# Expert matrices in chunks of 1024 columns, and rounding moved to ScalarE, in a two-layer hybrid decoder on Trainium2

## The chip, the cores and the metric

The kernel runs on one core of a Trainium2 (trn2) chip. The metric is device microseconds of one execution, lower is better; runs are compared by their median. Names of engines: PE (TensorE, matmuls), ACT (ScalarE), DVE (VectorE), POOL (GpSimd), SP (SyncE, which issues the transfers).

## The reference

256 tokens of 1024 features go through two layers. Each has a mixer of four head groups and a cross-attention; the first layer ends in a dense SwiGLU (width 2816), the second in eight SwiGLU experts of width 3584, two for each token. A last RMSNorm follows. Only the experts are touched by the change:

```python
def moe_swiglu(h, router, w1, w3, w2):
    logits = (h @ router).astype(F32)
    top_v, top_i = lax.top_k(logits, TOP_K)
    gates = jax.nn.softmax(top_v, axis=-1)
    dense_gate = jnp.sum(jax.nn.one_hot(top_i, N_EXPERTS, dtype=F32) * gates[..., None], axis=-2)
    y = jnp.zeros(h.shape, F32)
    for e in range(N_EXPERTS):
        y = y + swiglu(h, w1[e], w3[e], w2[e]).astype(F32) * dense_gate[..., e:e + 1]
    return y.astype(h.dtype)
```

with `swiglu(h, w1, w3, w2) = (silu(h @ w1) * (h @ w3)) @ w2`, all in float32.

## The kernel before

The weights of the experts are 352 MB, and each is read once in this run. A matmul in the format fp32r is fast but rounds its inputs, so each weight tile is split: ACT rounds it (`w_hi`, line 764), DVE subtracts what was rounded from the tile in place (`ring_lo`, line 1240), and PE multiplies with both parts (line 1715).

**Jobs.** A job is one expert with at most 128 of its tokens. On the device the tokens are ranked per expert. An expert with more than 64 tokens (and always the first) is a *full* job; the others are *small* jobs of at most 64 tokens. A loop over the full jobs comes first, then one over the small ones. In a full job PE makes three products for each weight tile: x_hi w_hi, x_hi w_lo, x_lo w_hi. In a small job the tokens' rounded part stands in columns 0 to 63 of the stationary operand and the rest in 64 to 127 (`xg_both`), so two products do: w_lo and w_hi.

**Units, slots, pieces.** A job's weights are 21 units of 2 MB (2.097 million bytes): `NCH` = 7 chunks of 512 hidden columns, each with a unit of the first matrix, one of the third and one of the second. The order (`JOB_UNITS`) is (1,0), (3,0), then for c from 1: (1,c), (3,c), (2,c-1), and (2,6) at the end. SP loads unit after unit into a ring of seven slots as PE frees them (`job_loads`, line 428); a unit of the first or third matrix is 1024 rows of 2 KB, one of the second 512 rows of 4 KB. Each unit is cut into pieces (`CUTS`), the first two units into three of 1024, 1024 and 2048 columns of the tile, all others into two of 2048: 44 pieces, in the same order on ACT, DVE and PE. There are `NB` = 4 buffers for `w_hi`: ACT may round piece i once PE has started piece i-3 (`piece_free`); DVE follows ACT (`hi_ready`), PE follows DVE (`lo_ready`).

**What stands between the pieces.** The order is written out by hand: before piece i each engine does what is due there (`after(unit)` = last piece of the unit + `LEAD` = 3).
- Full job, ACT: silu of the first matrix's rows (`first_rows`, line 732) at after(1,c); the rounding of the turned activations (`transposed`, line 718) one piece behind after(1,c+1), for the last chunk at the last piece. DVE: silu times third rows (line 1221) at after(3,c), and the difference `at_lo` (line 1089). PE transposes the activations (`transpose_act`, line 1722) behind the next chunk's first matrix.
- Small job: ACT copies both matrices' rows to SBUF (lines 737 and 759), PE folds the two halves of the rows together while it turns them (line 1727, eight matmuls, 16 records in the trace), ACT takes the silu (line 741), and DVE makes three chained steps in `small_act` (line 1204): product, rounding copy, difference.

```python
dve.wait_ge(S["j_s"], cn[c])
dve.tensor_tensor(s_act, v3(s_sil, 0, 256, 4), v3(ps[4], 256, 512, 4), mult).then_inc(S["j_m"], 1)
dve.wait_ge(S["j_m"], cn[c])
dve.tensor_copy(at_hi[:, :, 0:SMALL], s_act).then_inc(S["j_th"], 1)
dve.wait_ge(S["j_th"], cn[c])
dve.tensor_tensor(at_hi[:, :, SMALL:P], s_act, at_hi[:, :, 0:SMALL], sub).then_inc(S["j_t"], 1)
```

- The products of chunk c go to PSUM bank 2(c mod 2) for the first matrix and the next bank for the third, so two chunks have banks of their own. Turned activations use bank 4, the outputs of the second matrix banks 6 and 7.
- Once a job, PE combines the job before (line 1669: eight matmuls with the one-hot matrix `hotT`), DVE adds the result to `h` (line 1093), copies the gate column and the slot matrix, and makes the next job's slot matrix by four comparisons (line 1067). At the end of a job PE transposes the slot matrix (line 1750) and gathers the next job's tokens (line 1659), ACT rounds them (line 706), DVE subtracts (line 1080).

Ahead of the expert stage the final norm's gain vector is loaded into a tile of its own.

## Time and profile before

| | |
|---|---|
| Median of 3 runs | 1572.08 us (1569.6 to 1574.46) |
| Profiled execution | 1573.55 us |
| its span, first to last instruction | 1571.5 us |
| Busy: PE / DVE / ACT / POOL | 1457.9 / 1131.2 / 912.0 / 51.8 us |
| Mean granted clock of PE | 0.975 |
| Moved by DMA | 433.45 MB, 276 GB/s over the span |
| Time between gathers, small jobs | 111.2 us |

The profiled execution lies 1.5 us above the median. The page gives busy time by engine and by group of instructions; a matmul's end is modelled, so PE's busy time doesn't say by itself that PE sets the pace. For that the stretches, the chain of what ended last and the waits are read. In a timeline line the columns are start (us from the span's start), duration in us, engine, line, operation, output <- inputs, form and count; the bracket is the idle time of the engine before it and what ended it. Instructions without a wait overlap by some hundredths of a microsecond, so distances of starts are used rather than durations.

### The profile page before, as it was taken

The page shows a single profiled execution, that of the slowest core. Times are in us where ns is not written, and L with a number is a line of the kernel's source. Part 1 is how long each engine was busy: PE and PEld are TensorE (multiplying, and loading weights), DVE is VectorE, ACT ScalarE, POOL GpSimd, SP SyncE. Part 2 cuts the span into 40 slices and gives each one's busy share as a digit, 9 for nine tenths or more (in the row PEclk, how much of TensorE's full clock was granted, in tenths as well). Part 3 has the DMA queues.
Part 4 walks back from the last instruction along what each step waited for, and adds up shares of the span by engine and source line. Part 5 has one row for each costly group of instructions (what it writes and reads, how often), then busy time and mean ns, then how long its engine had stood idle before and what let it go on. Part 6 is the DMA issues. An engine that isn't in the chain of part 4 may idle for free.

```text
span 1571.5 us, 19090 instructions
## 1 busy us (share of the span) xinstructions
PE 1457.9 (93%) x7242; PEld 1148.2 (73%) x7242; DVE 1131.2 (72%) x1214; ACT 912.0 (58%) x891; POOL 51.8 (3%) x64
## 2 busy tenths in 40 slices
PE   5999979999899997899999999999899899899897
PEld 4776669999777665788788776767677677677675
DVE  1615245555351525888888899999999999999997
ACT  2222244444222222767677688788787887887885
POOL 0130000000023000000000000000000000000000
PEclk9999979999999997999999999999999999999998
DMA  8532613551742064699799999999999999999991
GB/s 300 176 107 80 211 57 124 199 180 62 243 136 101 27 225 177 216 370 368 276 362 362 330 380 396 392 393 396 393 396 393 395 393 395 394 394 394 394 397 46
DMA packets 190708, 433.45 MB, mean 276 GB/s; under 512 B 5678, under 2 KB 30276, under 8 KB 190660
## 3 DMA queue, kind: packets, MB, share of 16 engines
q1 hardware_dynamic: 190468, 432.25, 74.8%
q8 instruction: 33, 0.54, 0.1%
q0 software_dynamic: 192, 0.53, 0.1%
q14 instruction: 15, 0.12, 0.0%
HBM read 431.71 MB, written 1.05 MB: 275 GB/s over the span
## 4 chain that ended last, share of the span: by engine, by line
PE 64%; DVE 18%; issue 11%; ACT 5%; DMA 1%; SPq 0%; DVEq 0%; ACTq 0%; PEldq 0%
PE bank L1715 25%; PE bank L1311 12%; DVE ring_lo L1240 11%; PE bank L1288 7%; PE bank L1293 5%; PE bank L1569 4%; ACT w_hi L764 3%; PE bank L1727 3%; PE bank L1659 2%; PE bank L1278 2%; PE bank L1609 1%; DVE h L1098 1%; PE bank L1464 1%; DVE y_lo L1087 1%; ACT r L661 0%
## 5 line engine op out<-in xcount | busy, mean ns | idle before, releaser
L1240 DVE TENSOR_TENSOR ring_lo<-ring,w_hi 128x2048 fp32r<-128x2048 f32 (+1 forms) x352 | 753.7, 2188 | 46.6 <-ACT w_hi L764 46.0
L764 ACT ACTIVATE w_hi<-ring 128x2048 fp32r<-128x2048 f32 (+1 forms) x352 | 627.3, 1833 | 30.9 <-PE bank L1715 30.8
L1715 PE MATMUL bank<-w_hi,xg 128*128 128x512 f32 x1120 | 413.2, 397 | 8.7 <-DVE ring_lo L1240 8.7
L1715 PE MATMUL bank<-ring_lo,xg 128*128 128x512 f32 x896 | 367.1, 410 | 26.4 <-DVE ring_lo L1240 23.2
L1715 PEld LDWEIGHTS bank<-w_hi,xg 128*128 128x128 f32 x1120 | 212.7, 190 | 53.7 <-DVE ring_lo L1240 10.4
L1715 PEld LDWEIGHTS bank<-ring_lo,xg 128*128 128x128 f32 x896 | 169.1, 189 | 101.0 <-DVE ring_lo L1240 68.8
L1715 PE MATMUL bank<-ring_lo,at_hi 128*128 128x512 f32 x448 | 184.0, 411 | 20.7 <-DVE at_hi L1211 16.1
L1715 PE MATMUL bank<-w_hi,at_hi 128*128 128x512 f32 x448 | 176.5, 394 | 0.0
L1715 PEld LDWEIGHTS bank<-ring_lo,at_hi 128*128 128x128 f32 x448 | 84.0, 187 | 67.5 <-issue 31.4
L1038 DVE TENSOR_TENSOR wf_lo<-ring,wf_hi 128x1024 fp32r<-128x1024 f32 x66 | 80.5, 1223 | 62.2 <-ACT wf_hi L677 62.2
L677 ACT ACTIVATE wf_hi<-ring 128x1024 fp32r<-128x1024 f32 x66 | 69.6, 1058 | 72.6 <-PE bank L1311 71.1
L1288 PE MATMUL bank<-xnT,ring 128*128 128x256 f32 (+2 forms) x448 | 102.7, 389 | 3.5 <-DVE xnT L806 2.9
L1311 PE MATMUL bank<-x_hi,wf_hi 128*128 128x256 f32 x352 | 100.8, 286 | 4.6 <-DVE x_lo L1051 4.6
L1311 PE MATMUL bank<-x_hi,wf_lo 128*128 128x256 f32 x352 | 100.9, 287 | 0.0
L1311 PE MATMUL bank<-x_lo,wf_hi 128*128 128x256 f32 x352 | 99.7, 283 | 0.0
L1288 PEld LDWEIGHTS bank<-xnT,ring 128*128 128x128 f32 (+2 forms) x448 | 80.8, 183 | 23.0 <-DVE xnT L806 3.4
L1715 PEld LDWEIGHTS bank<-w_hi,at_hi 128*128 128x128 f32 x448 | 84.3, 188 | 16.0
L1727 PEld LDWEIGHTS bank<-diag,memT 128*128 128x128 f32 x672 | 81.4, 191 | 3.5
L1727 PE MATMUL bank<-diag,memT 128*128 128x64 f32 x672 | 79.5, 271 | 0.0
L1293 PE MATMUL bank<-ring,xnT 128*128 128x256 f32 (+2 forms) x320 | 77.9, 398 | 0.0
L1311 PEld LDWEIGHTS bank<-x_hi,wf_hi 128*128 128x128 f32 x352 | 67.3, 191 | 5.7 <-issue 4.8
L1293 PEld LDWEIGHTS bank<-ring,xnT 128*128 128x128 f32 x320 | 55.8, 190 | 21.0 <-issue 16.0
(319 smaller groups left out, 1476.2 us busy)
## 6 DMA issues: line engine op xcount, KB each, us to landing
ring<-in_moe_w SPq DMA_DIRECT2D x168, 2048.0 KB, 13.0
ring<-in_ffn_w SPq DMA_DIRECT2D x18, 1536.0 KB, 6.7
ring<-in_w_in SPq DMA_DIRECT2D x6, 2048.0 KB, 15.1
ring<-in_w_out SPq DMA_DIRECT2D x8, 1024.0 KB, 4.9
ring<-in_ffn_w SPq DMA_DIRECT2D x3, 2048.0 KB, 7.6
ring<-in_w_in SPq DMA_DIRECT2D x4, 1024.0 KB, 16.1
ring<-in_xa_wkv SPq DMA_DIRECT2D x2, 2048.0 KB, 12.8
ring<-in_w_in SPq DMA_DIRECT2D x2, 1184.0 KB, 5.6
```

Of the source, the lines that this page charges most:

```text
L677: act.activation(as_piece(w, ffn_buf(wf_hi, i)), weights, ACT.Copy).then_inc(S["hi_ready"], 1)
L764: act.activation(w_hi[:, i % NB, 0:cols.stop - cols.start], ring[:, slot_of(u), cols], ACT.Copy)\
L1038: dve.tensor_tensor(as_piece(w, ffn_buf(wf_lo, i)), weights, as_piece(w, ffn_buf(wf_hi, i)), sub)\
L1240: dve.tensor_tensor(ring_lo[slot_of(u)][:, cols], ring[:, slot_of(u), cols], w_hi[:, i % NB, 0:cols.stop - cols.start], sub).then_inc(S["l ...
L1278: i = mm(xT(kt, bank0)[:, P * t:P * t + P], src[:, t, P * kt:P * kt + P], diag[:, t, :], start=True, stop=True)
L1288: i = mm(dst, w[:, k, :], src[:, k, :], start=k == 0, stop=k == KT - 1)
L1293: i = mm(dst, src[:, k, P * t:P * t + P], w[:, k, :], start=k == 0, stop=k == KT - 1)
L1311: ins = mm(dst, x, y, start=opens and n % 3 == 0, stop=closes and n % 3 == 2)
L1569: i = mm(ps[2 * t + half][:, :], mixT[:, 2 * m + k, P * t:P * t + P], w[:, k, 512 * half:512 * half + 512], start=i4 == 0 and k == 0, stop ...
L1659: i = mm(ps[2 + kt // 4][:, P * (kt % 4):P * (kt % 4) + P], xr[:, t, P * kt:P * kt + P], hot[:, t, :], start=t == 0, stop=t == TT - 1)
L1715: ins = mm(dst, st_, mv, start=opens, stop=closes, skip_group_check=small)
L1727: i = mm(ps[4][:, 256 * x + SMALL * f:256 * x + SMALL * f + SMALL], s_rows[x][:, P * f:P * f + P], fold, start=True, stop=True)
```

## The change

Chunks are now 1024 columns wide, three of them and one of 512 (`CHUNKS` = 2, 2, 2, 1), and a chunk has as many units of each matrix as it has halves of 512. A unit of the first or third matrix is then 512 rows of 4 KB (half of the matrix's rows), and there are still 21 units and 44 pieces. The first two units, which are cut into three pieces, are now both of the first matrix. The first matrix's products go to banks 0 and 1, the third's to 2 and 3, one chunk at a time, so PE waits for ACT's reading of the first rows (`j_s`) before the next chunk. All steps between the pieces do both halves of a chunk. Their places: rows of the first matrix are read four pieces behind the unit's last piece, turned activations four or five behind, for the last chunk two pieces before the job's end; PE turns the last chunk between the two second-matrix units of the chunk before. In small jobs ACT now rounds the turned activations (`turned_hi`) and DVE makes product and difference in two places. `WHOLE` is empty, so that no tile is left unsplit. The final gain vector is loaded into a ring slot after the last job's loads.

```diff
-NCH = FE // FC
+CHUNKS = (2, 2, 2, 1)
+NCH = len(CHUNKS)
+CHUNK0 = tuple(FC * sum(CHUNKS[:d]) for d in range(NCH))
...
-LEAD = 3
-JOB_UNITS = [(1, 0), (3, 0)] + [x for c in range(1, NCH) for x in ((1, c), (3, c), (2, c - 1))] + [(2, NCH - 1)]
+def job_units():
+    def of(w, d):
+        return [(w, d, part) for part in range(CHUNKS[d])]
+    units = of(1, 0) + of(3, 0)
+    for d in range(1, NCH):
+        units += of(1, d) + of(3, d) + of(2, d - 1)
+    return units + of(2, NCH - 1)
+JOB_UNITS = job_units()
...
+WHOLE = ()
...
-def after(unit):
-    return LAST[UNIT_OF[unit]] + LEAD
-def job_cols(i):
+def last_piece(w, d):
+    return LAST[UNIT_OF[w, d, CHUNKS[d] - 1]]
+def rows1_at(d, small):
+    return last_piece(1, d) + (4 if small else NB)
+def rows3_at(d, small):
+    return min(last_piece(3, d) + (3 if small else NB), JOB_PIECES - 4)
+def turned_at(d, small):
+    return JOB_PIECES - 2 if d == NCH - 1 else last_piece(1, d + 1) + (4 if small else NB + 1)
+def job_cols(i, small):
     u, lo, hi = CUTS[i]
-    return u, slice(lo, hi)
+    return u, slice(3072 if small and JOB_UNITS[u] in WHOLE and lo == 2048 else lo, hi)
...
-                for u, (w, c) in enumerate(JOB_UNITS):
+                for u, (w, d, part) in enumerate(JOB_UNITS):
                     slot = ring[:, slot_of(u), :]
                     sp.wait_ge(slot_free[slot_of(u)], 1)
                     sp.wait_ge(slot_free[slot_of(u)], turns[u // RING])
+                    width = CHUNKS[d] * FC
                     if w == 2:
-                        dst, src = v3(slot, 0, 4096, 4), A["moe_w2"][0, ex, FC * c:FC * c + FC, :]
+                        r0 = CHUNK0[d] + FC * part
+                        dst, src = v3(slot, 0, 4096, 4), A["moe_w2"][0, ex, r0:r0 + FC, :]
                     else:
-                        dst, src = v3(slot, 0, 4096, KT), A[f"moe_w{w}"][0, ex, :, FC * c:FC * c + FC]
+                        rows = 4096 // width * P
+                        dst = v3(slot, 0, 4096, 4096 // width)
+                        src = A[f"moe_w{w}"][0, ex, rows * part:rows * part + rows, CHUNK0[d]:CHUNK0[d] + width]
...
+            sp.wait_ge(slot_free[slot_of(0)], 1)
+            sp.wait_ge(slot_free[slot_of(0)], sp.snap(job_turns(n_jobs)[0]))
+            sp.dma_start(fnorm, A["final_norm"].rearrange("(e d) -> e d", e=1).broadcast_to([P, D]))\
+              .then_inc(arrived[slot_of(0)], 16)
...
+                def rows1(d):
+                    act.wait_ge(S["j_h1"], cn[d])
+                    if d and not small:
+                        act.wait_ge(S["j_a"], cn[d - 1])
+                    for x in halves(d):
+                        i = act.activation(j_sil[:, FC * x:FC * x + FC], ps[x][:, :], ACT.Copy if small else ACT.Silu)
+                    i.then_inc(S["j_s"], 1)
+                def small_rows3(d):
+                    act.wait_ge(S["j_h3"], cn[d])
+                    for x in halves(d):
+                        i = act.activation(s_rows[1][:, FC * x:FC * x + FC], ps[2 + x][:, :], ACT.Copy)
+                    i.then_inc(S["j_a"], 1)
+                def small_silu(d):
+                    act.wait_ge(S["j_tps"], cn[d])
+                    for x in halves(d):
+                        i = act.activation(s_sil[x], ps[4 + x][:, 0:256], ACT.Silu)
+                    i.then_inc(S["j_hid"], 1)
+                def turned_hi(d):
+                    act.wait_ge(S["j_m" if small else "j_tps"], cn[d])
+                    for x in halves(d):
+                        if small:
+                            i = act.activation(at_hi[:, 4 * x:4 * x + 4, 0:SMALL], s_act[x], ACT.Copy)
+                        else:
+                            i = act.activation(at_hi[:, 4 * x:4 * x + 4, :], v3(ps[4 + x], 0, 512, 4), ACT.Copy)
+                    i.then_inc(S["j_th"], 1)
                 for i in range(JOB_PIECES):
                     if i == NB - 1:
                         for half in range(2):
                             yrow_out(j, half)
-                    for c in range(NCH):
-                        last = i == JOB_PIECES - 1 if c == NCH - 1 else i == after((1, c + 1)) + 1
-                        if not small and i == after((1, c)):
-                            first_rows(c)
-                        if last and small:
-                            small_silu(c)
-                        elif last:
-                            transposed(cn[c])
-                        if small and i == after((1, c)) + 1:
-                            first_rows(c)
-                        if small and i == after((3, c)):
-                            act.wait_ge(S["j_h3"], cn[c])
-                            act.activation(s_rows[1], ps[2 * (c % 2) + 1][:, :], ACT.Copy).then_inc(S["j_a"], 1)
-                    u, cols = job_cols(i)
+                    for d in range(NCH):
+                        if small and i == turned_at(d, True):
+                            small_silu(d)
+                        if i == turned_at(d, small) + small:
+                            turned_hi(d)
+                    for d in range(NCH):
+                        if i == rows1_at(d, small):
+                            rows1(d)
+                        if small and i == rows3_at(d, True):
+                            small_rows3(d)
+                    u, cols = job_cols(i, small)
...
+                def rows3(d):
+                    dve.wait_ge(S["j_s"], cn[d])
+                    dve.wait_ge(S["j_h3"], cn[d])
+                    for x in halves(d):
+                        cs = slice(FC * x, FC * x + FC)
+                        i = dve.tensor_tensor(j_act[:, cs], j_sil[:, cs], ps[2 + x][:, :], mult)
+                    i.then_inc(S["j_a"], 1)
+                    dve.sem_inc(S["j_m"], 1)
+                    dve.sem_inc(S["j_hid"], 1)
+                def small_hidden(d):
+                    dve.wait_ge(S["j_hid"], cn[d])
+                    for x in halves(d):
+                        i = dve.tensor_tensor(s_act[x], v3(s_sil[x], 0, 256, 4), v3(ps[4 + x], 256, 512, 4), mult)
+                    i.then_inc(S["j_m"], 1)
+                def turned_lo(d):
+                    dve.wait_ge(S["j_th"], cn[d])
+                    for x in halves(d):
+                        fs = slice(4 * x, 4 * x + 4)
+                        if small:
+                            i = dve.tensor_tensor(at_hi[:, fs, SMALL:P], s_act[x], at_hi[:, fs, 0:SMALL], sub)
+                        else:
+                            i = dve.tensor_tensor(at_lo[:, fs, :], v3(ps[4 + x], 0, 512, 4), at_hi[:, fs, :], sub)
+                    i.then_inc(S["j_t"], 1)
                 for i in range(JOB_PIECES):
                     if i == NB - 1:
                         for half in range(2):
                             yrow_out(j, half)
-                    for c in range(NCH):
-                        if not small and i == after((3, c)):
-                            dve.wait_ge(S["j_s"], cn[c])
-                            dve.wait_ge(S["j_h3"], cn[c])
-                            dve.tensor_tensor(j_act, j_sil[c % 2], ps[2 * (c % 2) + 1][:, :], mult).then_inc(S["j_a"], 1)
-                            dve.sem_inc(S["j_m"], 1)
-                        last = i == JOB_PIECES - 1 if c == NCH - 1 else i == after((1, c + 1)) + 1
-                        if last and small:
-                            small_act(c)
-                        elif last:
-                            transposed(cn[c])
+                    for d in range(NCH):
+                        if not small and i == rows3_at(d, False):
+                            rows3(d)
+                        if small and i == turned_at(d, True):
+                            small_hidden(d)
+                        if i == turned_at(d, small) + small:
+                            turned_lo(d)
...
+                                half, k = at // FC % CHUNKS[d], 4 * part + at // (CHUNKS[d] * FC)
+                                dst, opens, closes = ps[w - 1 + half], k == 0, k == KT - 1
                                 xh, xl = (xg_both if small else xg_hi)[:, k, :], xg_lo[:, k, :]
...
+                def rows_of(w, d):
+                    for part in range(CHUNKS[d]):
+                        ins = products(w, d, part)
+                    ins.then_inc(S[f"j_h{w}"], 1)
+                def turn(d):
+                    pe.wait_ge(S["j_a"], cn[d])
+                    for x in range(CHUNKS[d]):
                         for f in range(4):
-                            i = pe.transpose(ps[4][:, P * f:P * f + P], j_act[:, P * f:P * f + P], ident)
+                            rows = slice(FC * x + P * f, FC * x + P * f + P)
+                            if small:
+                                for w3 in range(2):
+                                    c0 = 256 * w3 + SMALL * f
+                                    i = mm(ps[4 + x][:, c0:c0 + SMALL], s_rows[w3][:, rows], fold, start=True, stop=True)
+                            else:
+                                i = pe.transpose(ps[4 + x][:, P * f:P * f + P], j_act[:, rows], ident)
                     i.then_inc(S["j_tps"], 1)
                 pe.wait_ge(S["j_gl"], j1)
-                products(1, 0).then_inc(S["j_h1"], 1)
-                products(3, 0).then_inc(S["j_h3"], 1)
+                rows_of(1, 0)
+                rows_of(3, 0)
                 combine(j)
-                for c in range(1, NCH):
-                    products(1, c).then_inc(S["j_h1"], 1)
-                    if c == 1:
+                for d in range(1, NCH):
+                    pe.wait_ge(S["j_s"], cn[d - 1])
+                    rows_of(1, d)
+                    if d == 1:
                         pe.wait_ge(S["j_cv"], j * 2 + 1)
-                    transpose_act(c - 1)
-                    products(3, c).then_inc(S["j_h3"], 1)
-                    pe.wait_ge(S["j_t"], cn[c - 1])
-                    if c == 1:
+                    turn(d - 1)
+                    rows_of(3, d)
+                    pe.wait_ge(S["j_t"], cn[d - 1])
+                    if d == 1:
                         pe.wait_ge(S["j_cv"], j * 2 + 2)
-                    products(2, c - 1)
-                transpose_act(NCH - 1)
+                    products(2, d - 1, 0)
+                    if d == NCH - 1:
+                        turn(d)
+                    products(2, d - 1, 1)
                 for t in range(TT):
                     i = pe.transpose(ps[5][:, P * t:P * t + P], hot_now[:, t, :], ident)
                 i.then_inc(S["j_gtps"], 1)
                 gather(j2)
                 pe.wait_ge(S["j_t"], cn[NCH - 1])
-                products(2, NCH - 1).then_inc(S["j_yps"], 1)
+                products(2, NCH - 1, 0).then_inc(S["j_yps"], 1)
```

## Rows read from the trace of the kernel before

**Rows 1.** Page, costliest group: line, engine, tiles, count, busy us, mean ns, idle before.

```profile
L1240 DVE TENSOR_TENSOR ring_lo<-ring,w_hi 128x2048 fp32r<-128x2048 f32 (+1 forms) x352 | 753.7, 2188 | 46.6 <-ACT w_hi L764 46.0
```

**Rows 2.** Stretches (full, small job): PE, PEld, DVE, ACT, POOL; clock; DMA; GB/s.

```profile
765.00:896.00 131.00, 128.98 (x578) 104.16 (x578) 110.07 (x76) 89.41 (x65) 0.00 (x0) 0.99 0.93 338
1122.16:1233.38 111.22, 103.17 (x490) 78.56 (x490) 106.96 (x82) 88.72 (x70) 0.00 (x0) 1.00 1.04 394
```

**Rows 3.** Chain that ended last, expert stage: start us, us, what.

```profile
631.09 8.27 PE bank L1715 x24
655.10 16.64 PE bank L1715 x72
785.20 16.79 PE bank L1715 x72
802.43 16.80 PE bank L1715 x72
1216.97 3.59 PE bank L1659 x32
1550.62 3.57 PE bank L1659 x32
```

**Rows 4.** Waits of DVE in one small job: us in total, times, longest.

```profile
DVE wsT L1207 <- ACT wsT L741: 1.9, 1, 1.9
DVE ring_lo L1240 <- ACT w_hi L764: 1.5, 6, 0.6
DVE xg L1080 <- ACT xg L710: 0.4, 1, 0.4
```

**Rows 5.** Timeline, one turn of a small job: DVE, PE's fold, ScalarE.

```profile
1171.44 8.89 DVE L1240 TENSOR_TENSOR ring_lo<-ring,w_hi 128x2048 fp32r<-128x2048 f32 x4
1180.25 0.41 DVE L1207 TENSOR_TENSOR wsT<-wsT,bank 128x256 f32<-128x256 f32 x1
1180.69 0.29 DVE L1209 CAST at_hi<-wsT 128x256 fp32r<-128x256 f32 x1
1181.02 0.42 DVE L1211 TENSOR_TENSOR at_hi<-wsT,at_hi 128x256 fp32r<-128x256 f32 x1
1181.36 2.28 DVE L1240 TENSOR_TENSOR ring_lo<-ring,w_hi 128x2048 fp32r<-128x2048 f32 x1
...
1175.72 1.89 PE L1727 MATMUL bank<-diag,memT 128*128 128x64 f32 x16
...
1177.65 0.39 ACT L741 ACTIVATE wsT<-bank 128x256 f32<-128x256 f32 x1 [1.25 <-PE bank L1727]
1177.93 0.60 ACT L737 ACTIVATE memT<-bank 128x512 f32<-128x512 f32 x1
1178.40 1.92 ACT L764 ACTIVATE w_hi<-ring 128x2048 fp32r<-128x2048 f32 x1
```

**Rows 6.** Timeline, end of a small job: hot transposes, ScalarE's and DVE's gathered rows.

```profile
1216.58 0.39 PE L1750 MATMUL bank<-cst,bc 128*128 128x128 f32 x2
1220.58 1.09 ACT L710 ACTIVATE xg<-bank 128x512 fp32r<-128x512 f32 x2 [1.62 <-PE bank L1659]
1221.70 1.29 DVE L1080 TENSOR_TENSOR xg<-bank,xg 128x512 fp32r<-128x512 f32 x2 [0.41 <-ACT xg L710]
```

**Rows 7.** Timeline, DVE: the slot comparisons for the next job.

```profile
1025.96 0.74 DVE L1072 TENSOR_SCALAR bc<-cst,jobt 128x64 f32<-128x64 f32 x4
```

**Rows 8.** Timeline, DVE at the start of the two full jobs, idle time in brackets.

```profile
641.81 6.70 DVE L1240 TENSOR_TENSOR ring_lo<-ring,w_hi 128x2048 fp32r<-128x2048 f32 x3 [3.97 <-ACT w_hi L764]
...
770.36 6.70 DVE L1240 TENSOR_TENSOR ring_lo<-ring,w_hi 128x2048 fp32r<-128x2048 f32 x3 [2.12 <-ACT w_hi L764]
```

**Rows 9.** Transfers in first, third and fifth small job: landing us, GB/s in 40 slices.

```profile
ring<-in_moe_w SPq DMA_DIRECT2D x22, 2048.0 KB, 12.5
...
GB/s 393 408 403 387 387 386 397 407 400 386 386 388 399 412 390 388 387 387 404 406 393 385 387 390 408 409 412 399 387 387 387 387 387 388 386 401 409 393 387 387
...
ring<-in_moe_w SPq DMA_DIRECT2D x21, 2048.0 KB, 14.8
```

More of the change, by code:

```diff
@@ L1719, in products @@
                                 ins.then_inc(slot_free[slot_of(u)], 1)
[L1720 to L1731 removed]
+                        if small and (w, d, part) in WHOLE and cols.start == 0:
+                            for half in range(2):
+                                at = 2 * 2 * FC + FC * half
+                                mm(ps[6 + half][0:SMALL, :], s_act[0][:, 2, :], ring[:, slot_of(u), at:at + FC],
+                                   start=False, stop=False, skip_group_check=True)
```

100 lines of the change are left out of this document (36 added, 64 removed).

## The prediction

> **What bounds the kernel now.** I read the page's busy times first: no engine stands alone, so the bound has to be found by stage. Its costliest group is the subtraction of the expert stage, 352 of them [rows 1], or 44 pieces in each of eight jobs, from 631 us to the end; the chain below shows that two jobs are full and six small. In the table of stretches [rows 2] one full job keeps PE busy for 129 of 131 us, one small job keeps DVE busy for 107.0 of 111.2 us. The clock granted is full speed in both (0.99 and 1.00 of 2.4 GHz). The chain [rows 3] gives the periods: 130.1 us for a full job (655.10 to 785.20) and, over three small jobs, (1550.62 - 1216.97) / 3 = 111.22 us. Inside a full job each chunk takes 17.23 us, and 72 matmuls fill 16.79 of it (0.233 us each), the four transposes the rest: PE without a gap. The waits of a small job [rows 4] show DVE idle for only 1.9 + 1.5 + 0.4 = 3.8 us. So small jobs cost what DVE does plus 3.8, and full jobs cost what PE does plus what is lost at their start.
>
> **Small jobs, what is taken off DVE.** Per chunk of 512, DVE now does product, rounding copy and difference, each behind a wait for the one before: 1180.25 to 1181.36, or 1.11 us [rows 5]. After, the copy is ScalarE's and the two left are not chained. I take 0.35 us for each (the difference is followed 0.34 us later by the next instruction), 0.69 together, so 0.42 less per chunk, 2.9 us less in seven. On ScalarE seven copies of 256 columns come in at 0.28 each, the pitch from its silu to its next instruction [rows 5]: 2 us where it is busy 88.7 of 111.2 [rows 2]; their cover is that slack, and uncovered they would be 2 us.
>
> A rule speaks against a part of this. The Trainium skill, VectorE: DVE Perf Modes, section on the DRAIN, says that DVE's flush after each instruction cannot be skipped by leaving semaphores out, so a semaphore costs nothing extra. By that rule only the copy goes, 0.29 us a chunk and 2.0 us a job, and the time would be 5 us above mine. The rows here show 0.45 from the product to the dependent copy but 0.34 from the difference to an independent instruction, so I keep 2.9.
>
> **Small jobs, what is put on DVE: waits.** ScalarE rounds at most to three pieces past the one that PE has started (four buffers w_hi). Call L the last piece of a first-matrix chunk; the fold of the chunk before follows it on PE. In the rows [rows 5] DVE ends the subtraction of L at 1173.66 (2.2 us a piece from 1171.44). PE multiplies L and folds, 16 records in 1.89. ScalarE then starts silu at 1177.65, a row copy at 1177.93, and rounding of L+4 at 1178.40, over at 1180.32. DVE, having done L+1 to L+3 and the 1.11 us, wants it at 1181.36: it is 1.0 us early. After the change the fold is of two chunks at once, 32 records (1.9 more), with two silus (0.28 more) and two copies (0.47 more): the rounded piece is there at 1182.97. DVE wants it at 1180.25 + 0.69 = 1180.94. **Stall: 2.0, with the 0.06 of a hand-over 2.1 us.** It comes three times a job. At the turn of the second chunk it is whole. At that of the first, DVE has the slot bookkeeping in front of it (0.74 for four comparisons [rows 7] and an estimated 0.2 for two copies of small tiles, the pitch of one of these comparisons), so 1.15. At that of the third only one copy follows (chunk of 512), so 1.6. Sum 4.85.
>
> The tail of the job is next (its pieces count from 0 to 43). Let 0 be the start of the subtraction of piece 39. It ends at 2.2, the two differences at 2.9, and PE starts pieces 38 and 39 at 3.0 (eight matmuls, 1.87 each). The fold of the last chunk now stands right behind them, before piece 40; silu starts 1.93 after the first fold [rows 5], at 8.85, and only then is piece 42 rounded, 9.15 to 11.1. DVE had pieces 40 and 41 ready at 7.5 (0.2 of it waiting for the rounding of 40), waits for the silu till 9.3 (1.75) and for piece 42 till 11.1 (1.5), and ends 42, the difference and 43 at 15.9. PE does 40 and 41 till 12.3; hot transposes and gather take 4.0 till ScalarE can round their result (1216.58 to 1220.58 [rows 6]) and 1.12 more till DVE's turn (1221.70): 17.5, another 1.6. Sum 5.05. Without queueing behind the fold these waits would be those of now, so the bounds of all stalls are 3.8 (as now) and 9.9; I take 9.9, since each step is a row of the same instruction in the same place.
>
> Queued behind each of these waits are all later roundings on ScalarE, and through them DVE and PE. No other added wait ends late: the wait of PE for j_s has four pieces of cover, and after piece 0 the order of PE and DMA is the same unit by unit.
>
> So a small job takes 111.2 - 3.8 - 2.9 + 9.9 = 114.4 us, **3.2 more, 19 us in six**.
>
> **Full jobs.** The work of PE is 7 x 17.23 + 8 combining matmuls at 0.233 + 4.0 for hot transposes and gather = 126.5 us, against 130.1: 3.6 are lost. The place is the start: ScalarE waits with piece 5 for the first three pieces' products, a table load and a silu, and DVE stands 3.97 and 2.12 us [rows 8]. From 631.09 to 655.10 [rows 3] PE has 17.23 + 1.87 of work, so 4.9 are lost in the first job. After, the first silu stands before piece 9 and behind piece 5, with three pieces (8.4 us) of PE as cover for 1.2 of silus, 1.9 of rounding and 2.2 of subtraction. What stays is about 0.6 and 0.5 of waiting for piece 2, by the same reckoning. Gain 4.3 + 3.1 = **7.4 us**. Bounds: 0, if the loss only moves, and 8.5. At the later turns of a full job the same batching costs nothing: a piece is 2.80 us of PE, DVE's answer comes within 5.3, and three pieces are 8.4. If that cover went, two chunks' silus and roundings (4 x 0.48) would be 1.9 us a turn.
>
> **Transfers.** No engine waits for them. In the slices of a small job the rate moves between 387 and 409 GB/s [rows 9]; 14 units of 2.097 MB at 387 and 7 at 409 give a mean of 394, as measured, so I take 387 for rows of 2 KB and 409 for rows of 4 KB: 111.8 us a job. That is a hair above the period, and indeed the time to landing creeps up from 12.5 to 14.8 us over five jobs. After, 19 of 21 units have 4 KB rows: 108.2 us, far under 114.4. I take nothing for it in the sum, which goes by DVE; a loss would need 4 KB rows slower than 2 KB ones, and the rates speak against that. The final gain vector's load moves to a free ring slot some 30 us before its use: nothing, or its one landing if the slot came free last.
>
> By the Trainium skill, DMA: Bandwidth & Descriptors, section on why small descriptors are slow, each packet costs 3 cycles beside one for each 32 bytes, which makes 4 KB rows only 2.2% faster than 2 KB ones. The rows show 5.7%, if the two levels are the two row lengths; by either, the transfers stay under the engines.
>
> **Sum.** 1573.55 (the profiled execution; its span is 1571.5) + 19.0 - 7.4 = 1585.2. The median of the runs is 1572.08, 1.5 lower, so I forecast **1584**, 0.8% slower.
>
> **The rivals.**
> - *The waits don't appear* (faster, 0.2). If PE and ScalarE absorb the longer turns, DVE's relief stands: 108.3 us a small job, just the transfers' 108.2. Then 6 x -2.9 - 7.4 from the median gives 1547. For it: the change takes work off the bounding engine, and PE is busy only 103.2 of 111.2. Against: only 1.0 us of lead is left at the turn now, and the lead is set by four buffers, not by PE's spare time.
> - *Half the waits* (about the same, 0.15). The mid-job stalls come but the tail costs no more than now's 2.9: 112.2 a job, +6 - 7.4, 1571.
> - *Leaving out waits on its own results gives DVE nothing* (slower, 0.1). Only the copy's 0.29 us goes, 2.0 a job instead of 2.9: 6 x 0.9 more than forecast, 1589. For it: DVE finishes one result before the next in all rows; against it the 0.11 between the two distances above. This is the DRAIN rule of the Trainium skill's VectorE page.
> - *Full jobs get nothing back* (slower, 0.1): if the start of the job merely waits elsewhere, +19, 1591.
> - *A wait feeds the next* (slower, 0.05): each late rounding makes the next turn late as well, so the second and third wait their 2.1 once more: 118.6 a small job, 1609. It decides from the point where PE is no longer level with DVE when L comes; the rows show it level within four pieces.
>
> **How the numbers follow.** My forecast as reckoned has 0.4, its own range 1578 to 1590 (stalls 9 to 10.5 a job). 0.3% (4.7 us) is about what a measurement of this kernel can tell from no change. Slower by more: 0.4 + 0.1 + 0.1 + 0.05 = 0.65; faster 0.2; the same 0.15. The range leaves out the first rival and the last, and so runs from 1562 (some of the waits absorbed) to 1595.
>
> **What would show it.** Right: small jobs of about 114.4 us, gather to gather; DVE idle near 10 us in each, of which some 2 us before ring_lo at the fifth piece after a first-matrix chunk, released by ScalarE; full jobs of 127; time to landing falling to 8 us or so, since the ring is no longer behind. Wrong: a small job under 112, a stall that isn't behind the 32-record fold, or full jobs still at 130.

## The result and the profile after

The changed kernel takes **1585.81 us** (1581.86 to 1587.47, 4 runs) beside 1572.69 for the kernel before (1569.6 to 1574.46, 4 runs). The ratio is 1.0084, 95% interval [1.0063, 1.0106]: slower by 13.1 us, with 1584 forecast.

From the page of the changed kernel, the busy times and the costliest group, which answers to [rows 1]:

```profile
PE 1456.6 (92%) x7242; PEld 1148.4 (73%) x7242; DVE 1118.6 (71%) x1172; ACT 928.1 (59%) x933; POOL 51.8 (3%) x64
...
L1306 DVE TENSOR_TENSOR ring_lo<-ring,w_hi 128x2048 fp32r<-128x2048 f32 (+1 forms) x352 | 755.0, 2190 | 60.1 <-ACT w_hi L818 58.3
```

DVE works 12.6 us less than before and the kernel is still slower: the idle time ahead of the subtractions grew from 46.6 to 60.1 us, and other waits of DVE came on top. The same kernel's table of stretches, for the second full job and two small ones (us, then PE, PEld, DVE, ACT, POOL; clock; DMA; GB/s), answers to [rows 2]:

```profile
746.85:873.67 126.82, 126.23 (x576) 102.55 (x576) 109.31 (x74) 91.45 (x64) 0.00 (x0) 1.00 0.94 347
1100.85:1216.00 115.15, 104.79 (x493) 79.70 (x492) 104.56 (x74) 90.83 (x77) 0.00 (x0) 0.99 1.00 386
1216.00:1329.58 113.58, 103.26 (x492) 78.56 (x492) 104.56 (x74) 90.82 (x77) 0.00 (x0) 1.00 1.00 384
```

The bounds of the stretches are the gathers in the changed kernel's chain (start us, us, what), which answers to [rows 3]:

```profile
746.85 3.59 PE bank L1725 x32
873.67 3.59 PE bank L1725 x32
...
1558.31 3.57 PE bank L1725 x32
```

A full job now takes 126.8 us. Six small ones take (1558.31 - 873.67) / 6 = 114.1 us, where before they took 111.2. DVE's busy time in one fell by 2.4 us, to 104.56, so its idle time (the period less the busy time) grew from 4.3 to 9.5 us, a little over twice what was taken off. The timeline of DVE in the changed kernel shows where, in the job from 1216.00 to 1329.58 (start us, us, instruction, idle time ahead of it in brackets). It answers to [rows 4] and to DVE's part of [rows 5]:

```profile
1220.73 1.29 DVE L1134 TENSOR_TENSOR xg<-bank,xg 128x512 fp32r<-128x512 f32 x2 [1.60 <-ACT xg L750]
...
1261.92 2.29 DVE L1306 TENSOR_TENSOR ring_lo<-ring,w_hi 128x2048 fp32r<-128x2048 f32 x1 [0.75 <-ACT w_hi L818]
...
1289.17 0.41 DVE L1270 TENSOR_TENSOR bc<-wsT,bank 128x256 f32<-128x256 f32 x1
1289.50 0.41 DVE L1270 TENSOR_TENSOR pwbd<-wsT,bank 128x256 f32<-128x256 f32 x1
1291.83 2.29 DVE L1306 TENSOR_TENSOR ring_lo<-ring,w_hi 128x2048 fp32r<-128x2048 f32 x1 [1.92 <-ACT w_hi L818]
1294.03 0.42 DVE L1278 TENSOR_TENSOR at_hi<-bc,at_hi 128x256 fp32r<-128x256 f32 x1
1294.37 0.42 DVE L1278 TENSOR_TENSOR at_hi<-pwbd,at_hi 128x256 fp32r<-128x256 f32 x1
1294.70 2.29 DVE L1306 TENSOR_TENSOR ring_lo<-ring,w_hi 128x2048 fp32r<-128x2048 f32 x1
...
1316.84 2.29 DVE L1306 TENSOR_TENSOR ring_lo<-ring,w_hi 128x2048 fp32r<-128x2048 f32 x1 [1.43 <-ACT w_hi L818]
...
1320.02 4.69 DVE L1306 TENSOR_TENSOR ring_lo<-ring,w_hi 128x2048 fp32r<-128x2048 f32 x2 [0.22 <-ACT w_hi L818]
1326.07 0.42 DVE L1270 TENSOR_TENSOR bc<-wsT,bank 128x256 f32<-128x256 f32 x1 [1.36 <-ACT wsT L788]
1327.88 2.29 DVE L1306 TENSOR_TENSOR ring_lo<-ring,w_hi 128x2048 fp32r<-128x2048 f32 x1 [1.39 <-ACT w_hi L818]
```

The brackets are the three turns (0.75, 1.92, 1.43) and the tail (0.22, 1.36, 1.39, 1.60): 8.7 us, where [rows 4] had 3.8. ScalarE at the second turn, same view and kernel:

```profile
1288.36 0.66 ACT L788 ACTIVATE wsT<-bank 128x256 f32<-128x256 f32 x2 [3.20 <-PE bank L1803]
1288.90 1.10 ACT L776 ACTIVATE memT<-bank 128x512 f32<-128x512 f32 x2
1289.86 1.94 ACT L818 ACTIVATE w_hi<-ring 128x2048 fp32r<-128x2048 f32 x1
...
1292.27 3.74 ACT L818 ACTIVATE w_hi<-ring 128x2048 fp32r<-128x2048 f32 x2
1296.32 1.09 ACT L782 ACTIVATE j_act<-bank 128x512 f32<-128x512 f32 x2 [0.31 <-PE bank L1778]
```

ScalarE stands 3.20 us for the fold of 32 records, where [rows 5] has 1.25 for 16, and has two silus and two row copies to do before it rounds the piece that DVE stands for. The small job's transfers in the changed kernel (KB each, median us from issue to landing) answer to [rows 9]:

```profile
ring<-in_moe_w SPq DMA_DIRECT2D x22, 2048.0 KB, 10.4
```

They land in 10.4 us instead of 12.5 to 14.8, and no wait of ScalarE in this job is for a transfer.

The spans of the two profiled executions are only 8.5 us apart (1580.0 and 1571.5), because the one shown here is the fastest of its four. From gather to gather: the first full job is 1.8 shorter and the second 3.8, the small jobs are 17.3 longer, the end 0.8 (1558.31 to 1580.0, against 1550.62 to 1571.5; PE starts its last combining matmuls 9.26 us behind the gather in both, so the gain vector's load costs nothing there). The other 4.0 are gained ahead of the experts, where the work is the same but for that load. There PE had a clock of 0.77 from 197 to 212 us in the kernel before, and of 1.00 from 197 to 209 in the other; 16 matmuls of that stretch take 10.21 and 7.15 us in the two chains, which is 3.1 of the 4.0.

### The profile page after: what moved, and what is told of

Read it like the earlier page. It is cut to its first block, busy times and chain, and to the rows that moved or that the text cites. A ratio compares the mean times of both kernels' runs of the same rounds, so it can differ in the third digit from the quotient of the medians.

```text
span 1580.0 us, 19030 instructions
## 1 busy us (share of the span) xinstructions
PE 1456.6 (92%) x7242; PEld 1148.4 (73%) x7242; DVE 1118.6 (71%) x1172; ACT 928.1 (59%) x933; POOL 51.8 (3%) x64
## 4 chain that ended last, share of the span: by engine, by line
PE 61%; DVE 18%; issue 11%; ACT 8%; DMA 1%; SPq 0%; DVEq 0%; ACTq 0%; PEldq 0%
PE bank L1778 21%; DVE ring_lo L1306 13%; PE bank L1377 12%; PE bank L1354 7%; PE bank L1359 5%; PE bank L1803 5%; ACT w_hi L818 4%; PE bank L1635 3%; PE bank L1725 2%; PE bank L1344 2%; PE bank L1675 1%; ACT memT L776 1%; DVE h L1151 1%; PE bank L1530 1%; DVE y_lo L1141 1%
## 5 line engine op out<-in xcount | busy, mean ns | idle before, releaser
L1306 DVE TENSOR_TENSOR ring_lo<-ring,w_hi 128x2048 fp32r<-128x2048 f32 (+1 forms) x352 | 755.0, 2190 | 60.1 <-ACT w_hi L818 58.3
L1377 PEld LDWEIGHTS bank<-x_hi,wf_lo 128*128 128x128 f32 x352 | 67.6, 192 | 0.8
L1377 PEld LDWEIGHTS bank<-x_lo,wf_hi 128*128 128x128 f32 x352 | 67.6, 192 | 0.0
## 6 DMA issues: line engine op xcount, KB each, us to landing
ring<-in_w_in SPq DMA_DIRECT2D x6, 2048.0 KB, 14.8
ring<-in_xa_wkv SPq DMA_DIRECT2D x2, 2048.0 KB, 12.5
```

Source lines behind the costliest of these rows:

```text
L1306: dve.tensor_tensor(ring_lo[slot_of(u)][:, cols], ring[:, slot_of(u), cols], w_hi[:, i % NB, 0:cols.stop - cols.start], sub).then_inc(S["l ...
L1377: ins = mm(dst, x, y, start=opens and n % 3 == 0, stop=closes and n % 3 == 2)
```

## The experiments

Each kernel was timed beside the kernel before, whose own median was 1572.18, 1570.33 or 1569.39; times are medians, and the changed kernel's 1585.81 stood beside 1572.69. So differences of 2 us between two experiments mean little.

### The wide turn made narrow

**The turn split.** Chunks stay 1024 wide, but each is turned in two halves of 512, one behind each unit of the next chunk's first matrix, with its own silu, product, copy and difference:

```diff
-                    turn(d - 1)
...
+                        turns((w, d, part))
...
-                    for d in range(NCH):
+                    for d, x in PARTS:
```

> The changed kernel, with each turn of 1024 columns done as two turns of 512, one behind each unit of the next chunk's first matrix (for the third chunk one ahead of it), each with its own silu, rounding and difference; the second matrix waits only for its own half. Everything else, 4 KB rows and ScalarE's rounding too, stays. Theory (the batching of the turn is what costs): the waits at the turns vanish and the tail of a small job waits 2.6 instead of 4.6 us or more, so a small job takes 107.5 to 108.5 us instead of 113.6 to 115.2, full jobs stay at 127; 1585.8 less 6 x 6.2 is about 1548, well under the kernel before. Rival (single banks and the wait for the first rows cost): no more than half of that comes, 1567 or later. Rival (DVE gains nothing from waits left out): 5 us later than the theory, 1553.

Measured **1546.77 us** beside 1572.18, ratio 0.9846 [0.9824, 0.9869]: as expected, and faster than both kernels. One small job of it in the table of stretches, and DVE's waits in it (us in total, times, longest):

```profile
1198.80:1307.23 108.43, 102.06 (x492) 78.81 (x492) 104.20 (x74) 90.97 (x77) 0.00 (x0) 1.00 1.03 406
```

```profile
DVE ring_lo L1316 <- ACT w_hi L828: 2.9, 6, 0.8
DVE xg L1144 <- ACT xg L762: 1.6, 1, 1.6
```

DVE has the same work as in the changed kernel (104.20 against 104.56 us), but only 4.5 us of waits. The width of the turn is what the change paid for; the rest of it is worth 1.5%. Banks that hold one chunk at a time, and PE's wait for ScalarE's reading of the first rows, are in this kernel too, so they are not the cause.

**The first matrix's row copies one piece later.** Of the four ScalarE instructions at a small job's turn, the two copies (0.94 us) move behind the awaited rounding:

```diff
-     return last_piece(1, d) + (4 if small else NB)
+     return last_piece(1, d) + (5 if small else NB)
```

> The changed kernel, with one thing moved: in small jobs ScalarE copies the first matrix's rows to SBUF one piece later, so that at a turn only the two silus stand between the 32-record fold and the rounding of the fifth piece. Theory (the chain fold, silu, copies, rounding makes VectorE wait): the three waits at the turns, 0.75, 1.91 and 1.43 us now, become about 0, 1.0 and 0.95, and new ones of about 0.5 appear one piece later at two turns, because the copies now stand there; 1.2 us less in a small job, 7 us less in all, near 1579. Rival (the waits come from somewhere else, such as transfers of 4 KB rows or banks used by one chunk at a time): the waits keep their size, and the time stays within 2 us.

Measured 1575.27 beside 1572.18, ratio 1.0025 [1.0005, 1.0044]: 10.5 us under the changed kernel by the medians, 7.3 by the spans of the profiled executions, where 7 was expected. Small jobs take 112.65 us, but for the first with 114.25. So 0.93 is gained once a job and not at each turn: the copies now make a second wait one piece later (0.69, 0.42 and 0.71 us), which takes much of it back. A stretch of half clock, told of below, comes in one small job here and in two in the changed kernel, at 1.57 us each.

**The last chunk's silu and product one piece later.**

```diff
-                        if small and i == turned_at(d, True):
+                        if small and i == turned_at(d, True) + (d == NCH - 1):
```

> The changed kernel, with the last chunk's silu of small jobs moved behind the rounding of piece 42, where before the change it also was nearly (one piece later). Theory (the end of a small job is a chain of PE: two pieces, fold, two pieces, gather; VectorE's two waits for silu and rounding, 1.36 and 1.38 us, only take up time that it would stand before the gathered rows): those two waits go, the one before the gathered rows grows from 1.6 to about 4, and the time stays within 2 us of the changed kernel. Rival (each of VectorE's waits counts by itself): 6 x 2.7, or 16 us less, 1570.

Measured 1585.31, ratio 1.0087 [1.0064, 1.0109]: nothing, as expected. The waits for the silu and for piece 42 are gone. Waits of 0.48 us (for the rounded activations) and 1.38 (for piece 43) come in their place, and the one for the gathered rows grew from 1.6 to 2.5, not to 4. With the 0.22 ahead of them they sum to 4.6 us, as in the changed kernel, and the small jobs take 113.6 and 115.15 as there. So DVE's waits in the tail are signs of PE's chain there (pieces 38 and 39, fold, 40, 41, gather), which sets the end.

### One part of the change undone

**The copy back on DVE.** The small jobs' rounding copy is DVE's again, with product, copies and differences together at the turn; all else is as changed:

```diff
-                        if i == turned_at(d, small) + small:
+                        if i == turned_at(d, small):
...
+                                    k = dve.tensor_copy(at_hi[:, 4 * x:4 * x + 4, 0:SMALL], s_act[x])
```

> The changed kernel, with one part undone: in small jobs VectorE makes the rounding copies again, and the differences right behind them, all at the turn. Its work grows by 0.3 us a chunk or more, 2 to 3 us a small job. Theory (VectorE stands idle at the turns, waiting for ScalarE's rounding, so what is put there is free, and the differences come out of the busy stretch behind it): waits at the turns shrink to about 0, 0.6 and 0.1 us, and the time does not rise but falls, by 1 to 1.5 us a small job, to about 1578. Rival (VectorE's busy time is what a small job costs): 6 x 2 to 3 us slower, 1598 to 1604.

Measured **1565.06** beside 1570.33, ratio 0.9959 [0.9942, 0.9976]. The kernel in which DVE does more is some 20 us faster than the changed one, and 13 faster than expected. Six small jobs give 6 x (114.1 - 111.47) = 15.8 of it. The profiled executions are 14.8 apart in span, because that of the changed kernel lies 4.0 under its median and this one 2.1 above. A small job of it, and DVE's timeline at its second turn:

```profile
1209.88:1321.35 111.47, 103.02 (x493) 78.55 (x492) 106.33 (x81) 88.59 (x70) 0.00 (x0) 1.00 1.02 395
```

```profile
1283.52 0.41 DVE L1270 TENSOR_TENSOR bc<-wsT,bank 128x256 f32<-128x256 f32 x1
1283.85 0.41 DVE L1270 TENSOR_TENSOR pwbd<-wsT,bank 128x256 f32<-128x256 f32 x1
1284.29 0.29 DVE L1296 CAST at_hi<-bc 128x256 fp32r<-128x256 f32 x1
1284.50 0.29 DVE L1296 CAST at_hi<-pwbd 128x256 fp32r<-128x256 f32 x1
1284.82 0.43 DVE L1278 TENSOR_TENSOR at_hi<-bc,at_hi 128x256 fp32r<-128x256 f32 x1
1285.16 0.42 DVE L1278 TENSOR_TENSOR at_hi<-pwbd,at_hi 128x256 fp32r<-128x256 f32 x1
1286.18 6.70 DVE L1311 TENSOR_TENSOR ring_lo<-ring,w_hi 128x2048 fp32r<-128x2048 f32 x3 [0.60 <-ACT w_hi L818]
```

From the first product to the awaited subtraction it is 2.66 us here (1283.52 to 1286.18) and 2.66 in the changed kernel (1289.17 to 1291.83). ScalarE's chain sets that distance. Here the copies and differences lie inside it; in the changed kernel DVE stands there for 1.92 us and does the differences afterwards, 0.67 us more a turn. And since PE has its activations earlier (it waits 2.38 us for the differences of the third chunk in the changed kernel, and not here), the last fold is earlier: the waits for the silu and for piece 42 (1.36 and 1.39) are not in this trace. DVE's work rose by 1.8 us a job (106.33 for 104.56), its waits fell from 8.7 to 4.6.

The same rows settle a rival. A product behind which nothing was waited for is followed 0.33 us later (1283.52), one whose result is waited for 0.44 later (1283.85); of the casts, 0.21 and 0.32. A wait on DVE's own result costs 0.11 us. The Trainium skill, VectorE: DVE Perf Modes, section on the DRAIN, says that a semaphore after each instruction costs nothing extra. These rows disagree.

**2 KB rows again.** The two halves of a chunk are blocks d and d + 3, no longer neighbours, so each unit has rows of 2 KB and goes in two transfers of 1 MB. In the changed kernel, and in the one with the split turn:

```diff
+def block_of(d, x):
+    return d + 3 * x if CHUNKS[d] == 2 else 6
...
+                            c0 = FC * block_of(d, b)
```

> The changed kernel, with chunks whose two halves of 512 columns do not lie side by side in memory, so that every row of the first and third matrix is read as 2 KB again; each unit comes by two transfers of 1 MB instead of one of 2 MB. The work of the other engines is the same. Theory (transfers set nothing here): 111.8 us of transfers stay under the 114.2 of a small job, so the time is within 3 us of the changed kernel, and only the time to landing grows. Rival (the changed kernel already lives by its faster transfers): several us slower, up to 6 x 2 = 12 if a small job takes 116 or more.

Measured 1584.37, ratio 1.009 [1.007, 1.011], with small jobs of 113.6 and 115.15 us: no difference.

> The kernel with split turns of the second experiment (1546.8 us, small jobs of 108.45), with the non-adjacent halves of the third: rows of 2 KB again, two transfers of 1 MB a unit. Theory (4 KB rows are worth something once VectorE's small job is shorter than the 111.8 us that 2 KB rows take): the transfers fall behind by 3.3 us a job, at first inside the ring's reserve, so the time to landing climbs job by job and the last jobs take 111 to 112 us; 3 to 12 us slower than with 4 KB rows, 1550 to 1559. Rival (row length never matters here): within 2 us of 1546.8 and a steady time to landing.

Measured 1553.19, ratio 0.9885 [0.9861, 0.9909]: some 6 us above the split turn with 4 KB rows. ScalarE's first wait from 1310 to 1530 us in it (us in total, times, longest) is one that the small jobs of the changed kernel and of the split turn with 4 KB rows don't have:

```profile
ACT w_hi L845 <- DMA ring<-in_moe_w: 11.5, 10, 1.7
```

The last two gathers in its trace (1418.22 and 1530.10) are 111.88 us apart, against 108.43 with 4 KB rows; the first two small jobs took 108.5 us here too, before the transfers had fallen behind. The prediction's 111.8, for 14 units at 387 GB/s and 7 at 409, is the transfers' own time, and it shows only once DVE's job is shorter. By the Trainium skill, DMA: Bandwidth & Descriptors, section on why small descriptors are slow, a packet costs 3 cycles beside one for each 32 bytes; an estimate from this has rows of 2 KB at 400 GB/s, 2.2% slower, and a job at 109.3 us. The one job that is bound by transfers sides with 387. The rows came in transfers of 1 MB here and not of 2, and no run has one without the other.

### One part of the change alone, in the kernel before

**The first silu of a full job one piece later.**

```diff
-                        if not small and i == after((1, c)):
+                        if not small and i == after((1, c)) + (c == 0):
```

> The kernel before, with one thing moved: in full jobs ScalarE's silu of the first chunk stands one piece later, behind the rounding of piece 5 instead of ahead of it. Small jobs are the same. Theory (the loss at a full job's start is this silu, which waits for three pieces' products ahead of a rounding that PE needs): VectorE's waits of 3.97 and 2.12 us there shrink, and with them most of the 4.9 and 3.6 us that PE loses, so 4 to 7 us less in all, 1566 to 1568. Rival (the loss is the table load and the hand-over between jobs, and the change gained its 7 us by something else, such as the order of the first units): no more than 1 us.

Measured 1565.37 beside 1570.33, ratio 0.9968 [0.9955, 0.998]. The second full job goes from 130.6 to 126.81 us (gathers at 746.23 and 873.04; 126.82 in the changed kernel), and DVE's waits of 3.97 and 2.12 [rows 8] become 1.42 and less. That is all of the change's gain in full jobs.

**Only the rounding copy to ScalarE.** The difference follows one piece later; chunks of 512:

```diff
+                        if small and c < NCH - 1 and i == after((1, c + 1)) + 2:
+                            act.wait_ge(S["j_m"], cn[c])
+                            act.activation(at_hi[:, :, 0:SMALL], s_act, ACT.Copy).then_inc(S["j_th"], 1)
```

> The kernel before, chunks of 512 and 2 KB rows as they were; only the rounding copy of small jobs' activations goes to ScalarE, and the difference follows one piece later (the last chunk keeps the old three steps). Six of seven chunks spare VectorE 0.42 us, 2.5 in a small job. Theory (relief counts where no wait takes it back, until the 2 KB rows' 111.8 us of transfers bind): small jobs of 108.7 to 109 us at first and a time to landing that climbs from 12.5 us by about 3 in each job; the time 10 to 15 us under the kernel before, 1560, of which the last jobs may lose some again to transfers. Rival (a wait on its own result costs VectorE nothing, only the 0.29 of the copy counts): 109.5 us a job, 10 us less at most. Rival (transfers bind at once): no gain, 1572.

Measured **1619.82** beside 1570.33, ratio 1.032 [1.0294, 1.0347]: a miss of 60 us. With chunks of 512, PE wants the difference right after the piece that now stands in front of it. PE's first wait from 1120 to 1237.5 us (us in total, times, longest), one of the six in its timeline, and the stretch of 3 us behind it:

```profile
PE bank L1724 <- DVE at_hi L1235: 12.8, 6, 4.0
```

```profile
1154.18 0.50 PE L1724 MATMUL bank<-ring_lo,at_hi 128*128 128x512 f32 x1 [3.96 <-DVE at_hi L1235]
```

```profile
1156.00:1159.00 3.00, 3.00 (x10) 2.40 (x9) 2.54 (x2) 1.76 (x2) 0.00 (x0) 0.62 0.36 146
```

PE stands 3.96 us, and in the stretch behind its clock is 0.62. The order of the copy and the difference costs more than the copy gives, and the clock has a large part in it: it falls to half speed sixteen times in the six small jobs, which take 713.2 us here (gathers at 879.45 and 1592.68) and 667.4 in the kernel before. At the 1.57 us a fall of the last section that is an estimated 25 of these 46 us. So this kernel does not measure the relief alone, and what that would be worth in the kernel before stays open.

### A longer fold in the kernel before

The fold's matmuls are issued again with the same inputs, four of eight or all: 24 or 32 records instead of 16, and no other work of the change.

```diff
-                        for x in range(2):
+                        for x in (0, 0, 1):
```

> The kernel before, with the fold of small jobs half as long again: four of its eight matmuls are made twice, into the same place with the same values, 24 records instead of 16, 0.95 us more on PE at each turn. Nothing is waited for that was not before. Theory (at a turn VectorE has 1.0 us of lead over ScalarE's rounding, and stands only past that; the end of a job is a chain of PE): nothing at the six turns inside a job, 0.95 us at its end, so small jobs of 112.2 and 6 us more in all, 1578. Rival (each matmul more on PE counts): 7 x 0.95 a job, 40 us more, 1612. Rival (PE has slack, 103 of 111 us busy): nothing.

> The kernel before, with all eight matmuls of the fold made twice, 32 records, 1.9 us more on PE at each turn, as long as the fold of 1024 columns in the changed kernel, but seven times a job. Theory: 0.9 to 1.0 us of standing at each of six turns and 1.9 at the end of the job, 7.3 to 7.9 us a small job, which then takes 118.5 to 119.1, and 44 to 47 us in all, 1616 to 1619: doubling the dose of the run beside it does seven times as much. Rival (in proportion): twice what 24 records cost.

Measured **1600.37** beside 1569.39, ratio 1.02 [1.0177, 1.0222], and **1630.7**, ratio 1.0396 [1.0373, 1.0418]: 31 and 61 us, where 6 and 44 to 47 were expected. The price is in proportion: 4.6 and 9.9 us a small job for 0.94 and 1.9 us at each of its turns. With 24 records it comes at five of the seven turns, 0.90 us each; the first (where DVE has the comparisons in front of it) and the last cost 0.1 together, though 0.95 was expected for the last. The kernel with 24 records, DVE and ScalarE at one turn:

```profile
1161.75 2.29 DVE L1240 TENSOR_TENSOR ring_lo<-ring,w_hi 128x2048 fp32r<-128x2048 f32 x1
1165.11 11.10 DVE L1240 TENSOR_TENSOR ring_lo<-ring,w_hi 128x2048 fp32r<-128x2048 f32 x5 [1.07 <-ACT w_hi L764]
...
1159.69 1.92 ACT L764 ACTIVATE w_hi<-ring 128x2048 fp32r<-128x2048 f32 x1
1162.68 0.60 ACT L759 ACTIVATE memT<-bank 128x512 f32<-128x512 f32 x1 [1.06 <-PE bank L1715]
1163.17 9.11 ACT L764 ACTIVATE w_hi<-ring 128x2048 fp32r<-128x2048 f32 x5
```

The piece L+4 (1161.75) is taken without a wait: its lead of 1.0 us was there. The next one is late, because ScalarE's copy of the third matrix's rows stands ahead of its rounding and waits for PE. That chain had no lead in the kernel before either. Its timeline shows it at five turns of a job, as a wait of 0.17 us:

```profile
1169.23 11.10 DVE L1240 TENSOR_TENSOR ring_lo<-ring,w_hi 128x2048 fp32r<-128x2048 f32 x5 [0.17 <-ACT w_hi L764]
```

## Why the prediction was right, and where it was off

- **Bound of the small jobs: right.** DVE's work plus its waits make the job, 104.56 + 8.7 = 113.3 of 113.58 us, but that would hold for any engine. What shows the cause is the split turn: nearly the same work (104.20), 4.2 us less of waits, and a job 5.2 us shorter (108.43). The undone copy shows that work alone doesn't decide: 1.8 us more of it, and a job 2.1 shorter.
- **DVE's relief: right by distances.** A chunk's product and difference take 0.34 us each, 0.68 instead of 1.11, as forecast. Busy time fell by 2.4 a job.
- **Waits: right in place, near in size.** Forecast 1.15, 2.1, 1.6 at the turns and 0.2, 1.75, 1.5, 1.6 in the tail, 9.9 in all; measured 0.75, 1.92, 1.43 and 0.22, 1.36, 1.39, 1.60, or 8.7. In two of the six jobs 1.57 of half clock came on top, which the forecast didn't have. The plain job took 113.58 where 114.4 was forecast, so without the clock six jobs are +14.1; with it the mean is 114.1 and six jobs are +17.3, forecast +19.0. That the sum for small jobs is so near is in part luck.
- **The step that was left out: the lead of the pieces behind L+4.** The 1.0 us is right for L+4. L+5 had none in the kernel before, as the longer folds showed, because the copy of the third matrix's rows stands ahead of it. The prediction reckons L+5 only in the tail (its 0.2). At the first two turns of the changed kernel a chunk has four pieces of the third matrix, so that copy stands ahead of L+7 (1296.32, behind the two roundings at 1292.27), and no piece behind L+4 waits. The forecast of these turns stands because of that, and the prediction gives no such reason: in this it was lucky.
- **Relief and waits were added as if independent, and are not.** Taking the copy off DVE is worth nothing where DVE then stands for ScalarE; with the differences behind the wait it costs. The copy on DVE gave 1565.06, not something above 1585.81. That run moves the differences too, so how much is the copy's and how much their place is not separated.
- **Full jobs: mechanism right, the first mis-sized.** -7.4 forecast, -1.8 - 3.8 = -5.6 measured. The second took what was forecast (126.8 for 127), but of the 3.8 us that it gained only some 2 were a wait of PE, where the prediction had the whole loss as waiting: behind the wait of 2.02 PE ran 12 matmuls at half clock, 1.56 us more (4.61 for 3.05, in the last section). The moved silu took away both. In the first, the 4.9 us counted as lost held 2.6 that were no wait: from 631 to 638 us the kernel before ran 19 matmuls at a clock of 0.62, where 30 fit at 0.233 us, and 11 x 0.233 is 2.6. The changed kernel has the same from 627 to 634 (the two stretches, one of either kernel):

```profile
631.00:638.00 7.00, 6.91 (x19) 5.45 (x20) 6.84 (x7) 4.96 (x6) 0.00 (x0) 0.62 0.00 0
```

```profile
627.00:634.00 7.00, 6.89 (x19) 5.45 (x20) 6.86 (x7) 4.87 (x6) 0.00 (x0) 0.62 0.00 0
```

- **Transfers: right.** Nothing at this period, and the 111.8 us of the old row length is real and hidden. They land in 10.4 us, where 8 or so was forecast.
- **The sum.** -5.6 + 17.3 is +11.7 where +11.6 was forecast: two errors of 1.8 us that cancel, and 3.1 of half clock in the small jobs fills what the waits fell short. The medians are 13.1 apart. The profiled execution is the fastest of its four, at a mean clock of 0.978 where the others have 0.973 to 0.975, and the kernel with the last silu moved shows four falls where this trace has two. So the medians' distance probably holds more of the clock, but no trace of a median execution shows it.

The rivals: *the waits don't appear* (1547) needs a narrow turn, and the kernel that has it came to 1546.77. *Half the waits* had the tail cost no more than 2.9 us; it cost 4.6. *Waits on own results are free* is refuted by the rows above. *Full jobs get nothing back* is refuted by the 5.6 us. *A wait feeds the next* did not come: behind the second turn nine pieces follow without idle time (from 1294.70).

## What to carry to other kernels

Count a hand-over as a chain: what must happen between the last piece of one stage and the piece that the bounding engine wants next, against the buffers' lead, for each of the pieces behind it, and take a wait of 0.2 us at every turn as a lead of nothing. Steps that are batched to save instructions come together, so their chain doubles while the buffers stay the same; keep the wide tiles and hand over in halves. Before work is moved off the bounding engine, look whether it will stand waiting at that very place: then the work was free there.

## What the runs showed of the hardware

**The clock falls in the middle of busy work.** In two of the six small jobs of the changed kernel, the third and the fifth, PE runs at half speed for some 3.4 us, at pieces 38 and 39. The table of stretches, the third job and the one behind it:

```profile
1206.00:1209.00 3.00, 3.00 (x9) 2.32 (x8) 2.90 (x2) 1.24 (x1) 0.00 (x0) 0.50 1.03 412
1321.00:1324.00 3.00, 3.00 (x16) 2.49 (x15) 2.90 (x2) 1.39 (x1) 0.00 (x0) 1.00 1.04 415
```

PE's timeline ahead of each:

```profile
1204.79 0.49 PE L1778 MATMUL bank<-ring_lo,at_hi 128*128 128x512 f32 x1 [2.38 <-DVE at_hi L1278]
...
1206.25 0.63 PE L1778 MATMUL bank<-w_hi,at_hi 128*128 128x512 f32 x1
...
1319.94 0.49 PE L1778 MATMUL bank<-ring_lo,at_hi 128*128 128x512 f32 x1 [2.38 <-DVE at_hi L1278]
```

Granted 0.50 is the level of 1.2 GHz; the matmuls come 0.43 us apart instead of 0.23. Both jobs have the same wait of 2.38 us 115 us apart, and only one loses its clock. The loss is the whole difference of 115.15 and 113.58.

The kernel before has such a pair too, in its two full jobs: the same piece behind the same wait (timeline), and the time of its twelve matmuls (chain):

```profile
644.16 0.50 PE L1715 MATMUL bank<-w_hi,xg 128*128 128x512 f32 x1 [2.02 <-DVE ring_lo L1240]
772.71 0.65 PE L1715 MATMUL bank<-w_hi,xg 128*128 128x512 f32 x1 [2.02 <-DVE ring_lo L1240]
```

```profile
644.16 3.05 PE bank L1715 x12
772.71 4.61 PE bank L1715 x12
```

With the row copies moved the wait at pieces 38 and 39 is 1.89 us, and the first of the six small jobs still loses its clock (chain of that kernel, first and second small job):

```profile
976.94 5.52 PE bank L1778 x16
1091.15 3.94 PE bank L1778 x16
```

With the last chunk's silu moved, and the wait still 2.38, it is four small jobs of six. With the turn split or the copy on DVE this wait is gone, and no small job has such a stretch. In the kernel with only the rounding copy moved, falls stand behind waits of 1.76 us too. So every fall in a small job of these traces stands behind a wait of PE of 1.76 us or more, but most such waits are without one. The wait alone doesn't decide it; what else does was not settled.

**A wait on an engine's own result** costs DVE 0.11 us, twice in one timeline (0.44 against 0.33, 0.32 against 0.21).
